# A transformer layer with mixture of experts on one core: a key/value chunk, the x transposes, the y norm and the tail in another order

**Profile.** How to read it: one execution, slowest core, us unless ns; L and a number is a source line. 1 busy time by engine, 2 the same in 40 slices (tenths; PEclk the granted TensorE clock), 3 DMA queues, 4 the chain that set the end, 5 groups by cost and what they waited for, 6 DMA issues and landing times.

```text
span 1497.5 us, 14865 instructions
## 1 busy us (share of the span) xinstructions
PE 1336.6 (89%) x5779; PEld 679.9 (45%) x5779; DVE 675.5 (45%) x1043; ACT 143.6 (10%) x394; POOL 56.7 (4%) x67
## 2 busy tenths in 40 slices
PE   3799999988999889989889889789889899989985
PEld 2778778777888533323323323223223233322331
DVE  6737787495997822332242152142232333232234
ACT  2120000095000200000000000000000000000002
POOL 1000000012000000000000000000000000000000
PEclk9899999999999899999999999999999999998998
DMA  9999999923999878999999999999999999999992
GB/s 346 399 399 402 400 363 352 365 76 100 352 390 409 330 291 341 425 425 426 425 430 425 426 428 427 424 428 427 425 426 426 427 425 427 427 425 426 427 423 87
DMA packets 101051, 569.02 MB, mean 380 GB/s; under 512 B 5104, under 2 KB 23792, under 8 KB 67600
## 3 DMA queue, kind: packets, MB, share of 16 engines
q1 hardware_dynamic: 100480, 567.67, 93.1%
q0 software_dynamic: 528, 0.78, 0.3%
HBM read 566.27 MB, written 2.16 MB: 380 GB/s over the span
## 4 chain that ended last, share of the span: by engine, by line
PE 72%; DMA 18%; DVE 4%; issue 3%; ACT 2%; SPq 0%; DVEq 0%; ACTq 0%
PE PS L1446 22%; DMA ring<-in_w_up 17%; PE PS L1469 11%; PE PS L1244 11%; PE PS L1428 8%; PE PS L1353 6%; PE PS L1249 4%; PE PS L1336 2%; PE PS L1410 2%; DVE W L1129 1%; DMA ring<-in_w_ada 1%; PE PS L1219 1%; DVE W L828 1%; PE PS L1271 1%; PE PS L1291 0%
## 5 line engine op out<-in xcount | busy, mean ns | idle before, releaser
L1446 PE MATMUL PS<-ring,W 128*64 128x512 f32 x1024 | 241.9, 631 | 32.0 <-DMA ring<-in_w_up 32.0
L1469 PE MATMUL PS<-ring,W 128*64 128x512 f32 x1024 | 233.5, 609 | 27.1 <-DVE W L1129 15.4
L1446 PE MATMUL PS<-ring,gysq 128*64 128x512 f32 x1024 | 229.1, 604 | 15.3 <-DMA ring<-in_w_up 11.4
L828 DVE SCALAR_TENSOR_TENSOR W<-ring,sm,W 128x1024 f32<-128x1024 f32 x180 | 230.7, 1282 | 17.0 <-DMA ring<-in_w_ada 4.3
L1107 DVE TENSOR_TENSOR r<-r,PS 128x512 f32<-128x512 f32 x128 | 88.0, 687 | 194.5 <-PE PS L1428 194.5
L1244 PE MATMUL PS<-r,ring 128*128 128x256 f32 x768 | 168.6, 382 | 1.7 <-ACT r L622 1.7
L1112 DVE TENSOR_SCALAR W<-W 128x256 f32<-128x256 f32 x32 | 21.4, 669 | 324.5 <-ACT W L761 324.5
L1446 PEld LDWEIGHTS PS<-ring,W 128*64 128x64 f32 x1024 | 82.0, 145 | 186.1 <-issue 186.1
L1244 PEld LDWEIGHTS PS<-r,ring 128*128 128x128 f32 x768 | 147.0, 192 | 23.3 <-ACT r L622 1.8
L1446 PEld LDWEIGHTS PS<-ring,gysq 128*64 128x64 f32 x1024 | 78.2, 139 | 164.1 <-issue 164.1
L1469 PEld LDWEIGHTS PS<-ring,W 128*64 128x64 f32 x1024 | 76.2, 140 | 163.3 <-issue 144.8
(11 more groups left out here) (232 smaller groups left out, 776.0 us busy)
## 6 DMA issues: line engine op xcount, KB each, us to landing
ring<-in_w_gate SPq DMA_DIRECT2D x64, 2048.0 KB, 24.9
ring<-in_w_up SPq DMA_DIRECT2D x64, 2048.0 KB, 26.9
ring<-in_w_down SPq DMA_DIRECT2D x64, 2048.0 KB, 25.9
ring<-in_w_ada SPq DMA_DIRECT2D x32, 2048.0 KB, 14.6
ring<-in_w_qkv SPq DMA_DIRECT2D x17, 2048.0 KB, 14.7
ring<-in_w_ada SPq DMA_DIRECT2D x32, 1024.0 KB, 16.3
ring<-in_w_o SPq DMA_DIRECT2D x8, 2048.0 KB, 13.8
ring<-u_scr SPq DMA_DIRECT2D x2, 2048.0 KB, 13.6
```

Source lines behind the costliest of these rows:

```text
L828: ins = V.scalar_tensor_tensor(total, w, cT[:, t:t + 1], total, ALU.mult, ALU.add)
L1446: last = mm(PS[64 * j:64 * j + 64, i % 2, :].rearrange("p (m n) -> p m n", m=2), hE[i % 2][:, k], w[:, :, t, 256 * j:256 * j + 256], start ...
L1469: last = mm(PS[64 * q:64 * q + 64, 4 + i2, :], hidT[:, b, 64 * j:64 * j + 64], w[:, b, 512 * ch:512 * ch + 512], start=(j + b == 0), stop= ...
```

**Timings so far.**

| what | before |
|---|---|
| median of 3 runs | 1499.29 us (1499.2 to 1501.3) |
| the profiled execution: time, span | 1499.59 us, 1497.5 us |
| TensorE busy | 1336.6 us (89%) |
| VectorE, ScalarE, GpSimd busy | 675.5, 143.6, 56.7 us |
| DMA | 569.02 MB, mean 380 GB/s |
| chain that ended last | PE 72%, DMA 18%, DVE 4%, issue 3%, ACT 2% |
| one row of w_ada on VectorE (L828) | 1282 ns |
| one set of column sums on TensorE (L1219), in the chain | 1.68 us |
| last part of the key/value chunk (L1258), in the chain | 287.17 us to 294.33 us |
| first scores (L1271), in the chain | at 296.35 us |
| DMA: w_gate, w_up and w_down, from issue to landing | 24.9, 26.9, 25.9 us |

**Reference program.**

```python
mod = silu(c) @ w_ada + b_ada                      # 2048 x 12288
sh1, sc1, g1, sh2, sc2, g2 = split(mod, 6)
h = rmsnorm(x, norm1_g) * (1 + sc1) + sh1
q_a, k_a, v_a, q_b, k_b, v_b = split(h @ w_qkv)    # 16 + 2 + 2 + 3 x 16 heads of 64
y_a = sliding_window_attention(q_a, k_a, v_a, sinks, bias_a)   # 16 heads, 2 key/value heads
y_b = moba_attention(q_b, k_b, v_b, bias_b)                    # 16 heads, one block: causal
y = concat(rmsnorm(y_a, swa_out_g), rmsnorm(y_b, moba_out_g)) @ w_o
x = x + g1 * y
h = rmsnorm(x, norm2_g) * (1 + sc2) + sh2
# router: the best of 4 groups, its best 2 of 8 experts, for each token; 32 experts
for e in range(32):
    out += gates[:, e] * ((silu(h @ w_gate[e]) * (h @ w_up[e])) @ w_down[e])   # 2048 x 512
x = rmsnorm(x + g2 * out, final_g)
```

**Modification.** The key/value chunk is loaded and multiplied at the begin of pass 4, into a bank of its own. The scores of heads 0 and 1 are placed behind the last two blocks of pass 4, and VectorE takes the logits of head 0 ahead of its last two rows. The x transposes move out of the heads: five stand in the last steps of the pipeline and three in w_o, over two banks. The norm of the sliding window half of y is taken two steps ahead of the end. Six parts of the router move ahead of two small matmuls, and seven position matmuls become six. In an expert group the scatter of the first two experts stands ahead of gate and up of the fourth; the fourth's down uses other banks. In the final norm the squares of both halves come ahead of both square roots, and the table of the square root is loaded ahead of them.

```diff
@@ stream_plan
+    qkv(QT, 0)
     qkv(3, 0)
...
-    qkv(QT, 0)
@@ ScalarE, heads
-                if h in X_AT:
-                    x_evac(X_AT.index(h))
-                if h == NH:
-                    A.activation(dmy, dmy, ACT.Sqrt)
-                if h == NH + 1:
+                if h == NH - 1:
                     act.wait_ge(yms_ok, 1)
                     A.activation(rowsA, rowsA, ACT.Sqrt).then_inc(yrt_ok, 1)
+                if h >= NH + 1 and h < NH + 6:
+                    x_evac(h - NH - 1)
@@ ScalarE, final norm
+            A.activation(dmy, dmy, ACT.Sqrt)
             for h in range(H):
                 for ch in range(4):
                     ...
+            for h in range(H):
                 act.wait_ge(f_rt, h + 1)
                 A.activation(rstd[:, h:h + 1], rstd[:, h:h + 1], ACT.Sqrt).then_inc(f_r, 1)
@@ VectorE, pass 4 and heads
+                    if q == QT - 1 and n == QB - 1:
+                        logits(0)
                     for _ in range(EACH[q][n]):
                         row()
...
+            logits(1)
+            columns(2)
...
+                if h == NH + 4:
+                    dve.wait_ge(yrt_ok, 1)
+                    link(V.reciprocal(rowsA, rowsA))
+                    for b in range(KT // 2):
+                        normal_y(b, rowsA, ynA_ok)
@@ VectorE, result of an expert
+                bank = 0 if i == 3 else 4
@@ TensorE, pass 4
+                if q == QT - 1:
+                    keys_values()
...
+                        if q == QT - 1 and k == 3 and b >= 2:
+                            scores(b - 2)
@@ TensorE, heads and w_o
-                if h in X_AT:
-                    turn_x(X_AT.index(h))
...
+                if h >= NH + 1:
+                    turn_x(h - NH - 1)
...
-                    if half == 0 and b < 2:
-                        turn_x(len(X_AT) + b)
+                    if half == 0 and b == 0:
+                        for j in range(5, KT // 2):
+                            turn_x(j)
+                        pe.wait_ge(xT_ok, KT // 2)
...
+                if g == 3:
+                    for n in range(8, 14):
+                        router_part(n)
@@ TensorE, router positions
-            mm(PS[:, 7, E:2 * E], tri, R_mem[:, 1], start=True, stop=False)
-            mm(PS[:, 7, E:2 * E], ones, R_mem[:, 0], start=False, stop=True)
-            mm(PS[:, 7, 2 * E:3 * E], ones, R_mem[:, 0], start=True, stop=False)
+            mm(PS[:, 7, E:3 * E], ones, R_mem[:, 0].unsqueeze(1).to_broadcast([P, H, E]), start=True, stop=False)
+            mm(PS[:, 7, E:2 * E], tri, R_mem[:, 1], start=False, stop=False)
             mm(PS[:, 7, 2 * E:3 * E], ones, R_mem[:, 1], start=False, stop=True).then_inc(pos_ps, 1)
@@ TensorE, down of an expert
-                    if i % 2:
-                        pe.wait_ge(yd_ok, 8 * g + 2 * i)
+                    bank = 0 if i == 3 else 4
+                    if i == 1:
+                        pe.wait_ge(yd_ok, 8 * g + 2)
@@ TensorE, expert group
                 hid_transpose(1)
                 down(1)
-                gate_up(g, 3)
                 hid_transpose(2)
                 scatter(2 * g)
+                gate_up(g, 3)
                 sel_transpose(2 * g + 1, 1)
                 down(2)
                 hid_transpose(3)
                 down(3)
                 scatter(2 * g + 1)
```

More of the change, by code:

```diff
@@ L144, in qkv @@
     def qkv(q, k):
-        add("qkv", (q, k), "qkv", 4 * (4 * q + k + 1) if q < QT else 4 * 4 * QT + 1)
+        if q < QT:
+            add("qkv", (q, k), "qkv", 4 * (4 * q + k + 1))
+        else:
+            add("qkv", (q, k), "kv", 1)
     def wo(g, half):
@@ L349, in layer_kernel @@
         silu_e, silu_c = sem("silu_e"), sem("silu_c")
-        qkv_ok = sem("qkv_ok")
+        qkv_ok, kv_ps, kv_ok = sem("qkv_ok"), sem("kv_ps"), sem("kv_ok")
         s_ps, lg_ok, p_ok, ysq_ok = sem("s_ps"), sem("lg_ok"), sem("p_ok"), sem("ysq_ok")
@@ L392, in layer_kernel @@
         EACH = [[2, 1, 2, 1, 2, 1, 2, 1, 2, 2, 1, 1, 1, 2, 2, 1]] * (QT - 1) + [[1, 2] * 7 + [1, 2]]
-        X_AT = [18, 20, 22, 24, 26, 28]
         block = ctx.enter_context(nc.Block())
@@ L436, in read_by @@
             def read_by(sp, who, value):
-                sp.wait_ge({"pe": pe_chunk, "qkv": qb_ps, "rows": rows_ok, "bias": lg_ok, "x": tx_ps, "wo": wo_ps}[who], value)
+                sp.wait_ge({"pe": pe_chunk, "qkv": qb_ps, "rows": rows_ok, "bias": lg_ok, "x": tx_ps, "wo": wo_ps, "kv": kv_ps}[who], value)
             def load(s, turn, dst, src):
@@ L643, in _ @@
             A.activation(dmy, ones[:, 0:1], ACT.Exp)
-            act.wait_ge(qb_ps, QT * QB + 1)
-            ps = PS[:, 0, :]
+            act.wait_ge(kv_ps, 1)
+            ps = PS[:, 6, :]
             for g in range(KVA):
@@ L648, in _ @@
                     A.activation(kTa[64 * r:64 * r + 64, 2 * g + r, :], ps[64 * g:64 * g + 64, 0:T], ACT.Copy)
-            A.activation(v_sb[:, :, 0:P], ps[:, T:2 * T].rearrange("p (h n) -> p h n", h=H), ACT.Copy).then_inc(qkv_ok, 1)
+            A.activation(v_sb[:, :, 0:P], ps[:, T:2 * T].rearrange("p (h n) -> p h n", h=H), ACT.Copy).then_inc(kv_ok, 1)
             def exps(h):
@@ L682, in x_evac @@
                 act.wait_ge(tx_ps, j + 1)
-                A.activation(x1T[:, 2 * j:2 * j + 2, :], PS[:, 7, :].rearrange("p (b t) -> p b t", b=2),
+                A.activation(x1T[:, 2 * j:2 * j + 2, :], PS[:, (7, 1)[j % 2], :].rearrange("p (b t) -> p b t", b=2),
                              ACT.Copy).then_inc(xT_ok, 1)
@@ L693, in _ @@
                     squares((h - 8) // 2)
-                if h in X_AT:
-                    x_evac(X_AT.index(h))
-                if h == NH:
-                    A.activation(dmy, dmy, ACT.Sqrt)
-                if h == NH + 1:
+                if h == NH - 1:
                     act.wait_ge(yms_ok, 1)
                     A.activation(rowsA, rowsA, ACT.Sqrt).then_inc(yrt_ok, 1)
-            for j in range(len(X_AT), KT // 2):
+                if h >= NH + 1 and h < NH + 6:
+                    x_evac(h - NH - 1)
+            for j in range(5, KT // 2):
                 x_evac(j)
@@ L772, in expert_group @@
                 hidT_evac(1)
+                hidT_evac(2)
                 exp_gate(3)
-                hidT_evac(2)
                 selT_evac(2 * q + 1)
@@ L897, in _ @@
             dve.wait_ge(u_out, 16)
[L898 to L916, removed]
             def logits(h):
@@ L928, in logits @@
                                        scalar=high, op0=ALU.add, op1=ALU.min, accum_out=nmx[:, h, 1:2]).then_inc(lg_ok, 1)
+            dve.wait_ge(small_in, 16)
+            link(V.tensor_scalar(nsink, sink, -1.0, None, ALU.mult))
+            for q in range(QT):
+                if q:
+                    dve.wait_ge(qkv_ok, QB * q)
+                for n in range(QB):
+                    if q:
+                        add_part(q, n)
+                    if q == QT - 1 and n == QB - 1:
+                        logits(0)
+                    for _ in range(EACH[q][n]):
+                        row()
+                    if q < QT - 1 and n == 12:
+                        shift_scale(q + 1)
+                    if q == 2 and n == 8:
+                        columns(0)
+                    if q == 3 and n == 14:
+                        columns(1)
+            logits(1)
+            columns(2)
             def normalise(h):
@@ L941, in y_evac, with normal_y @@
                 V.tensor_copy(yT[:, b, :], PS[:, 4 + b % 2, 0:T]).then_inc(y_ok, 1)
+            def normal_y(b, scale, ok):
+                V.scalar_tensor_tensor(yT[:, b, :], yT[:, b, :], goT[:, b:b + 1], scale, ALU.mult, ALU.mult).then_inc(ok, 1)
             for h in range(NH + 6):
-                if h == NH:
+                if h == NH - 1:
                     dve.wait_ge(yss_ps, 1)
@@ L950, in _ @@
                     y_evac((h - 7) // 2)
-                if h < NH:
+                if 2 <= h < NH:
                     logits(h)
[L954 to L961, removed]
+                if h == NH + 4:
[3 more added lines that the diff above has]
+                        normal_y(b, rowsA, ynA_ok)
             dve.wait_ge(yss_ps, 2)
@@ L1128, in result @@
                     rows = slice(64 * q, 64 * q + 64)
-                    V.tensor_tensor(ydv[64 * (i % 2):64 * (i % 2) + 64, :, q, :], PS[rows, 4:6, :],
+                    V.tensor_tensor(ydv[64 * (i % 2):64 * (i % 2) + 64, :, q, :], PS[rows, bank:bank + 2, :],
                                     g2v[rows, :, q, :], ALU.mult).then_inc(yd_ok, 1)
@@ L1224, in _, with keys_values, scores @@
             column_sums(0)
+            def keys_values():
+                w = on_ring(pe, "qkv", (QT, 0)).rearrange("p (t n) -> p t n", t=KT)
+                for t in range(KT):
+                    mm(PS[:, 6, 0:T], w[:, t, 0:P], hT[:, t, :], start=(t == 0), stop=(t == KT - 1))
+                for h in range(H):
+                    for t in range(KT):
```

(31 more changed lines are left out.)

**After the run.** Run time stayed within half a per cent, down by 0.21%.

The changed kernel takes 1497.93 us (median of 22 runs, 1493.51 to 1499.57), the kernel before 1500.49 us (22 runs). The ratio is 0.9979, with a 95% interval of 0.9972 to 0.9986: about 3 us faster, where 14.3 us were forecast. The profiled execution of the changed kernel took 1496.06 us, with a span of 1494.3 us.

What follows compares the result with a forecast made beforehand. The prediction held the experts bound by DMA (1.01 at 426 GB/s). Tail 10, heads 2.5, y norm 4.5, w_o transposes -2, router 0.8, start of the heads -1.5 sum to 14.3 us saved: 1485 us, range 1480 to 1491.

Steps and rivals of the forecast that it cites:

- What is saved ahead of the experts counts in full: Stages before the experts: time saved there starts the experts' DMA-bound stream sooner and reaches the end undiminished.
- The start of the heads loses 1.5 us: Start of heads: two last rows (2.6 us) and column sums (1.7) lose cover, against copy and first scores hidden: 1.5 lost.
- The heads gain 2.5 us from six ScalarE evictions, and transposes in w_o cost 2 us: Heads: six evictions of 0.58 us leave ScalarE-filled steps, about 2.5 us saved; w_o: three transposes with evictions cost 2 us.
- The y norm gains 4.5 us: End of heads into w_o: the 1.74 us reciprocal and paced first w_o block (5.16 us) shrink by about 4.5 us.
- The router gains 0.8 us: Router: the changed order was to take 0.8 us less.
- The last expert group gains 8 us: Last expert group: scatter fills the landing wait, last down loses its 2.25 us wait; together some 8 us sooner.
- The final norm gains 2 us: Final norm: 1.28 us table load and four squares leave the path, four 1.2 us products stand behind the roots: 2 us.
- The other side: Eight expert groups: early scatter frees ring slots late, DMA dry 2 us each, 16 us, 1501 us; doubted, slower 0.03.

**Why the prediction was right in direction and wrong in size.**

The direction was right and the size was not: 14.3 us were forecast, about 3 came (1497.93 us against 1500.49, ratio 0.9979). The main cause is that blocks of TensorE were moved to places where they have to wait for VectorE, and that TensorE runs at half its clock behind such a wait. The forecast had the wait for the rows at the start of the heads, but not the half clock behind it, and in the last group it had neither. At the start of the heads TensorE idles 3.46 us for two vector rows and its column sums then take 3.57 us for 1.68. In the last expert group it idles 2.26 us ahead of the scatter that was to fill a wait, and the scatter takes 9.18 us for 7.60. The last scatter, whose wait of 2.6 us is an old one, takes 9.18 us for 7.67. With matmuls that nobody reads in these three idle stretches, and nothing else altered, the kernel took 1491.02 us, a ratio of 0.9935: by the ratios 6.6 us (give or take 3) of the missing 11 come back, in the profiled executions 5.4, of which 4.4 at the filled places. This takes away the half clock but not the waits.

By the traces, the 11.1 us that are missing lie here: 1.8 at the start of the heads, 4.5 between the end of the heads and the experts (norm, transposes, router, gather), 4.5 in the last expert group, and 0.4 in the rest.

**What is saved ahead of the experts counts in full: right.** Over eight kernels the first gate and up of the experts started between 534.30 and 541.53 us. For the five that kept the changed expert code and its clock, the rest took 955.9 to 957.1 us, so it held within 1.2 us. DMA's share was 1.01 at 426 GB/s before and after. But what was passed on was a loss of 2.3 us, and not a gain of 4.3.

**The start of the heads loses 1.5 us: the term was mis-sized, 3.3 us.** The prediction saw that VectorE's last two rows of w_ada and the column sums on TensorE lose their cover. (The rows ran under the 14 us of the key/value chunk; the sums ran behind it, from 294.33 us, while ScalarE copied the keys and values.) It took the column sums at 1.7 us, their time in the kernel before. In the changed kernel TensorE idles 3.46 us for the rows, and the sums then take 3.57 us at a granted clock of 0.50. With the chunk put back, and the first two heads' scores and logits with it, the kernel took 1494.02 us; with only the two rows taken under the chunk, at the begin of pass 4, 1492.64 us (ratio 0.9946).

**The heads gain 2.5 us from six ScalarE evictions, and transposes in w_o cost 2 us: right as a pair.** Between the logits of head 2 and the first sum of squares (step 28 of the heads) the changed kernel gains 2.2 us; behind it, up to the second sum of squares, the transposes cost 2.1 us. With the transposes alone put back the kernel took 1498.03 us, ratio 0.9980: the times do not tell the move from nothing.

**The y norm gains 4.5 us: mis-sized, 1.0 us with the transposes in their old place and 2.6 us with them in the new one.** The pacing of the first w_o block does go (3.69 us for 5.16), but the reciprocal does not start sooner; it starts at 358.55 us where it was at 357.46. It waits for a copy of y, the copy waits for the values, the values for an eviction on ScalarE, and ScalarE now loads the square root's table (1.28 us) and takes the root ahead of that eviction. In the kernel before the same load stood behind it, and these values started at 353.89 us for 357.29 now. With the norm alone put back w_o's first block ended 2.6 us later, and the kernel took 1500.05 us, ratio 0.9994.
The Trainium skill, in "ScalarE: Activation LUTs", section "What ACT_TABLE_LOAD costs", has such a load at about 1283 ns; the trace shows 1.28 us.

**The router gains 0.8 us: failed, a tenth.** TensorE had nothing to wait for between the end of w_o and the last router part, so another order of the same matmuls could not help: that stretch took 3.8 us before and 4.2 after. The position matmuls took 3.35 us before and 2.92 after, both at a granted clock of 0.50; at the gather 0.1 us is left.

**The last expert group gains 8 us: the step that failed most, 3.5 us.** The prediction let the scatter of the first two experts start with TensorE's wait for the landing and run for 7.60 us, so that gate and up of the fourth expert would end about 1 us later than before. But the scatter cannot start before VectorE has the result of the expert ahead of it: of the wait of 3.94 us, 2.26 us stay idle. It then takes 9.18 us, because its first steps run at a clock of 0.62. Counted from the first gate and up, the last one ended 4.4 us later and not 1, although it ran in 13.95 us for 16.89, at full clock. Behind it the scatter's 7.6 us were gone and the last down lost 1.8 us of its wait, as forecast. The last scatter, priced as before, took 1.5 us more (9.18 us for 7.67). Together 3.5 us were saved up to the end of the last scatter. With only the order put back the kernel took 1501.76 us, ratio 1.0006, so the order itself is worth 4 us.

**The final norm gains 2 us: right.** From the end of the last scatter to the end of the span it was 13.2 us before and is 11.2 after, with the four squares under the accumulation and the table loaded ahead of the last scatter.

**The other side** was a stream that runs dry in each group. Nothing of it is seen: 1.01 and 426 GB/s in the windows of the experts. In the last group the second half of the third expert's gate and up waits for its landing in either order; it starts 876.8 us behind the first gate and up in the changed kernel, and 876.7 us with the order put back.

As a sum, in us: start of the heads +3.3, inside the heads -2.2, from there to the experts +1.2 (norm, transposes, router and gather), the last group -3.5, the final norm -1.9. That is -3.2, the difference of the two spans. The +1.2 is -1.0 for the norm, +2.1 for the transposes, -0.1 for the router and +0.3 for the gather, whose matmuls the change does not touch.

**What stays open.** Why the last scatter ran at full clock in the kernel before, with the same 2.6 us of idle time ahead of it, was not tried alone. That kernel has another idle stretch, of 2.25 us, ahead of the last down. The kernel with only the order put back lacks that stretch, and its last scatter took 9.18 us; but it differs in other ways too. The unread matmuls gained 5.4 us in the profiled executions and 6.6 us by the ratios, and their share at each of the three places was read from the trace, not tried one by one.

**What to carry to other kernels.**

Before moving a long block of TensorE work to another place, list what other engines finish under it: here 14 us of matmuls hid two vector rows, and these became the path together with the sums that need them. A wait of TensorE that is new on the path should also be priced with the work behind it at half the clock: here that cost 1.9 us at the start of the heads and 1.6 us in the last group. And a block fills a wait only as far as the wait is long: subtract what the block itself has to wait for, and compare with the wait's own number before counting the block as free. Where VectorE idles at the begin of a stage and is late at its end, moving two operations to the begin was worth 5 us.

**What the runs showed of the hardware.**

- Behind 3.46 us without a matmul, 16 small matmuls took 3.57 us at a granted clock of 0.50 (1.2 GHz); with 3.60 us of unread matmuls in the same gap they took 1.95 us at 1.00 (2.4 GHz). Keeping TensorE busy with work that nobody reads made the kernel 6.6 us faster by the ratios, with no change of the path's own work. The Trainium skill, in "TensorE: Matmul & The Clock Gate", Part 1, says: "the default state is throttled, and activity releases the throttle". These runs agree, with 0.50 behind the idle stretch and 1.00 with the filled one.
- Idle stretches of 2.26 and 2.63 us were already enough, at two places, for a scatter to take 9.18 us instead of 7.60 and 7.67. In the kernel before, one such scatter behind 2.62 us of idle time kept a clock of 1.00, so the length of the last idle stretch alone does not decide. Behind 3.94 us of idle time its last gate and up took 16.89 us, with 0.50 in the first 3.6 us, where the same matmuls without such a wait took 13.95 us.
- A table load of ScalarE took 1.28 us each time. What it cost the kernel went by its place: moved ahead of one more eviction in the heads it delayed the values behind it, and moved into ScalarE's idle time ahead of the last scatter (at 1464.82 us) it left the path.
